# Value columns projected in the combination, and expert rows added to the residual by the gathers

### What does this kernel compute?

```python
def trunk_layer(x, ...):
    ...
    h = rms_norm(x, norm1_g) * (1.0 + sc1) + sh1
    qa, ia, fza, fzb, ga, qg, kg, vg, qw, kw, vw = split_proj(h @ w_in)
    ...
    x = x + g1 * (jnp.concatenate([o_a, o_g, o_w], axis=-1) @ w_out)
    h = rms_norm(x, norm2_g) * (1.0 + sc2) + sh2
    x = x + g2 * moe(h, router_w, router_b, w_gate_up, w_down)   # two experts of 16 for each token
    return x, new

# after both layers
y_prompt, y_sample = rms_norm(xp, final_g), rms_norm(xs, final_g)
```

### Which lines change?

In the combination, all first rows are gathered before all second rows, each gather adds to `x` in the transfer, and the second gather of a tile is issued after its first has landed. VectorE's two adds for each tile go, and so does the buffer `yab`; the squares wait for the gathers themselves. In the first layer, TensorE projects the next layer's value columns of tile t-1 after the turns of tile t (and the last tile's behind all turns) into PSUM banks 6, 7 and 5. The second layer's projection leaves its five `ia` items out; ScalarE copies the values from PSUM to `va` before the gates' evacuations, and the second turn of the attention heads, which writes bank 5, waits for that copy.

```diff
+        def values_ahead(t):
+            return PS[:, 5, 0:AW] if t == NT - 1 else PS[:, 6 + t // 2, AW * (t % 2):AW * (t % 2) + AW]
...
-            items = ([("ia", t) for t in range(NT)] + [(kind, t) for t in range(NT) for kind in ("glob", "win")]
+            items = (([("ia", t) for t in range(NT)] if layer == 0 else []) + [(kind, t) for t in range(NT) for kind in ("glob", "win")]
...
+                        if m == 1 and layer > 0:
+                            pe.wait_ge(s_vie, 1)
...
+                    if layer > 0:
+                        act.wait_ge(s_via, NT)
+                        for t in range(NT):
+                            last = act.activation(va[:, t, :], values_ahead(t), ACT.Copy)
+                        last.then_inc(s_vie, 1)
...
-                    for t in range(NT):
-                        for cc in range(2):
-                            pool.indirect_dma_start(out=yab[:, t, cc, :], out_offset=None, in_=y_dram,
-                                                    in_offset=bass.IndirectOffsetOnAxis(slot_i[:, cc, t:t + 1], 0))\
-                                .then_inc(s_cg[t], 16)
+                    for cc in range(2):
+                        for t in range(NT):
+                            if cc:
+                                pool.wait_ge(s_cg[t], 16)
+                            pool.indirect_dma_start(out=x[:, t, :], out_offset=None, in_=y_dram,
+                                                    in_offset=bass.IndirectOffsetOnAxis(slot_i[:, cc, t:t + 1], 0),
+                                                    compute_op=ALU.add).then_inc(s_cg[t], 16)
...
+                    def next_values(t):
+                        pe.wait_ge(s_eva, t + 1)
+                        pe.wait_ge(s_ev, t + 1)
+                        if t == 0:
+                            pe.wait_ge(s_win[B_QI], 16)
+                        for k in range(KC):
+                            ins = pe.matmul(values_ahead(t), hT[:, k, col(t)], wblk[:, B_QI, k, AW:2 * AW],
+                                            start=(k == 0), stop=(k == KC - 1), skip_group_check=True)
+                        ins.then_inc(s_via, 1)
...
                             for k in range(KC):
                                 ins = pe.transpose(PS[:, 2 * (t % 2) + k // 4, col(k % 4)], xn_next[:, t, col(k)], ident)
                             ins.then_inc(s_tr, 1)
+                            if t >= 1:
+                                next_values(t - 1)
+                        next_values(NT - 1)
...
-                            act.wait_ge(s_cm, 2 * t + 2)
+                            act.wait_ge(s_cg[t], 32)
                             act.activation(xn_next[:, t, :], x[:, t, :], ACT.Square, scale=1.0 / 32,
                                            accum_out=ss[:, t:t + 1]).then_inc(s_sq, 1)
...
-                        if i < NT:
-                            ya, yb = yab[:, i, 0, :], yab[:, i, 1, :]
-                            dve.wait_ge(s_cg[i], 32)
-                            dve.tensor_tensor(ya, ya, yb, ALU.add).then_inc(s_cm, 1)
-                            dve.wait_ge(s_cm, 2 * i + 1)
-                            dve.tensor_tensor(x[:, i, :], x[:, i, :], ya, ALU.add).then_inc(s_cm, 1)
```

More of the change, by code:

```diff
@@ L230, in program @@
         tt[0] = e0
-        yab = carve2(2 * NT * D).rearrange("p (t c n) -> p t c n", t=NT, c=2)
+        carve2(2 * NT * D)
         xn_next = carve2(NT * D).rearrange("p (t n) -> p t n", t=NT)
@@ L373, in clear @@
                 pool.sem_clear(layer_sems[n])
+        def values_ahead(t):
+            return PS[:, 5, 0:AW] if t == NT - 1 else PS[:, 6 + t // 2, AW * (t % 2):AW * (t % 2) + AW]
         for layer in range(DEPTH):
+            s_via = lsem("values_ahead")
             s_mv, s_w0, s_w1, s_w2, s_w3, s_w4 = (
@@ L546, in program @@
                                   "qk_vec", "qk_mean", "qk_rstd", "rotated", "z_turned", "turned_evac", "cache_turned", "cache_evac", "ctx_stored", "ctx_v_stored"))
-            s_hf = lsem("gates_multiplied")
+            s_hf, s_vie = lsem("gates_multiplied"), lsem("values_ahead_evac")
             if layer == 0:
@@ L1401, in program @@
             (s_ga0, s_ga1, s_ewg0, s_ewg1, s_ewd0, s_ewd1, s_ext, s_exe, s_eg, s_esg, s_et1, s_eh, s_etr, s_etc, s_ey, s_eye, s_eys0, s_eys1,
-             s_cg0, s_cg1, s_cg2, s_cg3, s_cg4, s_cm, s_all) = (
+             s_cg0, s_cg1, s_cg2, s_cg3, s_cg4, s_all) = (
                 lsem(n) for n in ("rows_gathered0", "rows_gathered1", "gate_up_load0", "gate_up_load1", "down_load0", "down_load1", "rows_turned2",
@@ L1406, in program @@
                                   "pair_gather0", "pair_gather1", "pair_gather2", "pair_gather3", "pair_gather4",
-                                  "combine_vec", "all_stored"))
+                                  "all_stored"))
             s_ga, s_ewg, s_ewd, s_eys = [s_ga0, s_ga1], [s_ewg0, s_ewg1], [s_ewd0, s_ewd1], [s_eys0, s_eys1]
```

### Where does the old version spend its time?

One profiled execution on the slowest core, in us unless ns is written; L12 is line 12 of the kernel. 1 busy time (PEld: TensorE's weight loads), 2 busy tenths in 40 slices (PEclk: granted clock), 3 DMA queues, 4 the chain that ended last, 5 costly groups with the idle time before them and its releaser, 6 DMA issues. The chain is left out here.

```text
span 1489.2 us, 18948 instructions
## 1 busy us (share of the span) xinstructions
PE 1298.7 (87%) x6682; PEld 781.2 (52%) x6683; DVE 633.4 (43%) x1312; ACT 348.3 (23%) x807; POOL 218.9 (15%) x197
## 2 busy tenths in 40 slices
PE   2999997799999899999659999779999966999980
PEld 1557754477744454544335776446775434454440
DVE  0111643677633523333351146257764343333335
ACT  3210002345511211111141000234552110111111
POOL 0000122531000011101020003064101001111004
PEclk9899999999999889999859999989999986999995
DMA  9610003547262689999452000353603224899945
GB/s 357 234 31 4 0 4 135 174 148 217 115 251 85 253 289 349 368 356 379 159 221 73 2 3 4 113 173 123 163 5 122 72 84 160 325 373 362 370 172 225
DMA packets 114570, 262.66 MB, mean 176 GB/s; under 512 B 10280, under 2 KB 19008, under 8 KB 114496
## 3 DMA queue, kind: packets, MB, share of 16 engines
q1 hardware_dynamic: 100816, 211.85, 40.4%
q0 software_dynamic: 8064, 29.36, 5.2%
q10 hardware_dynamic: 5616, 20.45, 3.4%
HBM read 230.38 MB, written 34.41 MB: 178 GB/s over the span
## 5 line engine op out<-in xcount | busy, mean ns | idle before, releaser
L1890 PE MATMUL PS<-W,T 128*128 128x512 f32 x544 | 243.2, 601 | 4.5 <-ACT T L1943 4.5
L1890 PEld LDWEIGHTS PS<-W,T 128*128 128x128 f32 x544 | 104.7, 193 | 136.1 <-issue 130.3
L667 PE MATMUL PS<-W,hT 128*128 128x384 f32 x320 | 129.8, 487 | 0.0
L1908 PE MATMUL PS<-W,T 128*128 128x512 f32 x272 | 125.9, 607 | 1.3 <-ACT T L1967 1.3
L2014 DVE TENSOR_TENSOR T<-PS,T 128x256 f32<-128x256 f32 x34 | 14.4, 425 | 217.4 <-ACT T L1954 217.4
L1522 PE MATMUL PS<-W 128*128 128x512 f32 x240 | 106.5, 594 | 0.0
L634 PE MATMUL PS<-hT,W 128*128 128x512 f32 x192 | 101.1, 609 | 0.0
L1450 POOL DMA_INDIRECT T<-h_rows,T x36 | 42.1, 1171 | 367.9 <-PE PS L1880 315.3
L1954 ACT ACTIVATE T<-PS 128x256 f32<-128x256 f32 x34 | 13.0, 383 | 312.2 <-PE PS L1890 312.2
L670 PEld LDWEIGHTS PS<-W,hT 128*128 128x128 f32 x320 | 60.9, 190 | 42.3
L1908 PEld LDWEIGHTS PS<-W,T 128*128 128x128 f32 x272 | 50.2, 195 | 52.7 <-issue 52.7
(11 more groups left out here) (287 smaller groups left out, 1989.2 us busy)
## 6 DMA issues: line engine op xcount, KB each, us to landing
W<-in_w_gate_up SPq DMA_DIRECT2D x34, 2048.0 KB, 12.9
W<-in_mod_w SPq DMA_DIRECT2D x19, 2048.0 KB, 8.2
W<-in_w_down SPq DMA_DIRECT2D x34, 1024.0 KB, 10.7
y_rows<-T ACTq DMA_DIRECT2D x34, 512.0 KB, 8.8
W<-in_w_in SPq DMA_DIRECT2D x8, 2048.0 KB, 14.9
T<-gate_lines SPq DMA_DIRECT2D x16, 512.0 KB, 7.1
y_rows<-cst SPq DMA_DIRECT2D x1, 7680.0 KB, 33.4
T<-in_mod_w SPq DMA_DIRECT2D x3, 2048.0 KB, 13.8
```

The costliest lines, as they stand in the source:

```text
L667: pe.matmul(out[:, 0:QW].rearrange("p (j v d) -> p j v d", v=KVH, j=G), lhsT, w[:, 0:QW].rearrange("p (v j d) -> p j v d", v=KVH, j=G), st ...
L1890: last = pe.matmul(PS[:, 2 + par, :], hgT[:, par, k, :], w[:, k, :], start=(k == 0), stop=(k == KC - 1))
L1908: last = pe.matmul(PS[:, 6 + b, :], haT[:, par, col(f)], w[:, f, col(b, 512)], start=(f == 0), stop=(f == 1))
```

### How fast was the old version?

| quantity | value |
|---|---|
| median of three runs | 1489.27 us |
| profiled execution, its own time | 1491.03 us |
| its span | 1489.2 us |
| TensorE matmul busy | 1298.7 us (87%) |
| VectorE busy | 633.4 us (43%) |
| ScalarE busy | 348.3 us (23%) |
| GpSimd busy | 218.9 us (15%) |
| mean granted TensorE clock | 0.94 |
| software DMA queue (the indirect transfers) | 8064 packets, 29.36 MB |

### What was expected?

Bound by short chains, not bandwidth alone, where the change acts; 4 to 5 us won in the first layer and 3 to 4 us at the end, less 1 to 2 us, give 1482 us, range 1473 to 1494.

### What happened to the run time?

New time over old: 1.007, so slower.

The changed kernel takes 1501.24 us, the median of four runs (1499.49 to 1501.72), against 1489.86 us for the kernel before beside it (1488.67 to 1491.21): a ratio of 1.007, with a 95% interval from 1.0055 to 1.0085. It is slower by 11 us; 1482 us was forecast. Its profiled span is 1499.5 us.

A forecast was written before the change was run, and what follows sets the result against it.

The forecast's parts named there:

- the price of the adding transfer: All gathers: 1.44 us each as for plain ones, plus 1 to 2 us in all for reading the destination, guessed.
- The other side: Accumulation doubles each gather's 1.44 us: end loses about 10 us, first layer hides it, about 1494 us; slower 0.19.
- the moved values: After the first layer: gates 15 us later, against 17.4 us of values and about 2 us saved; 4 to 5 won.
- The order of the gathers: First layer's combination: tile 0 complete after the sixth gather instead of the second, at 753 us against 749.8.
- The removed vector adds: End of the program: last gather lands at 1478 us, end comes near 1485.5 us, 3 to 4 us won.

### Why was the prediction wrong?

**Main cause.** The kernel became slower because a gather that adds to its destination holds the DMA queue about twice as long as a plain one. Ten plain gathers of 512 KB took 14.4 us of the 16 engines' time, ten adding ones 27.6 us, for the same packets and bytes. With the change complete except that the gathers were plain, in the same order and with the same waits, and VectorE did the adds, the kernel took 1486.2 us; with the adding gathers it took 1501.2 (beside them the kernel before took 1489.8 and 1489.9). That is 15.0 us, and the stages of the profiled executions agree: 7.1 us in the first combination and 7.6 in the second.

**The step that failed: the price of the adding transfer.** The prediction took 1.44 us for each gather from the plain ones, and put 1 to 2 us on the whole program for reading the destination, calling it a guess. That term was mis-sized: it measured 15.0 us in the time of the program, net of the vector adds that the transfers replace. In the first combination, the ten gathers hold the engines 13.2 us longer than plain ones. Two costs rose together: GpSimd needs 1.54 us, not 0.94, for one issue, and the engines need 2.76 us, not 1.44. The second binds, because the last adding gather was issued at 1479.44 us and its tile was read only at 1492.14, behind a full queue. With five of ten gathers adding, the queue was held for 21.2 us, between the two, and the time came to 1490.6 us, no change from before.

**The other side was named, with the right mechanism and too small a time.** The doubled transfer was the prediction's strongest opposite case, at 1494 us. It allowed for 10 us lost at the end of the program (measured: 8.2) and let the moved values hide the delay in the first layer. They hide little of it: the adding gathers lengthened the first combination by 10.3 us without the moved values (31.0 to 41.3) and still by 8.2 with them (40.7 to 48.9). The five value products and the turns between them are a chain of 20.6 us on TensorE that starts when tile 0 is whole, and tile 0 waits for the sixth gather. The values began 28.2 us after the first gather with adding transfers and 19.6 us with plain gathers in the old order, and the start of the gates moved with them, from 40.7 to 48.9 us. A chain that begins with the late data passes the delay on.

**The moved values: right in direction and about in size, though not term by term.** The prediction gave them 4 to 5 us: 17.4 us of values and 2 us of gates at the slow clock saved, against gates that start 15 us later, 3 of these because tile 0 is late by its new place in the order. With the new order and plain gathers the kernel took 1486.2 us, 3.6 less than the 1489.8 before; its profiled gates started 10.8 us later and the layer behind was 17.0 us shorter. With the old gathers the moved values alone brought 1483.4 us, 6.4 less, with gates 9.7 us later and a layer 19.9 us shorter. The 19.4 us to be saved lie within the 17.0 to 20.3 that four profiled kernels show, and one execution can't say more closely. What was wrong is the time that the values take in the new place. The prediction had 23.5 us from their start to the gates, with 4 us for slow matmuls; with the old gathers it was 21.1 us, and the first eight matmuls took 4.08 us against 3.62 for later ones. TensorE was granted 0.98 of its full clock, nearly the upper level of 2.4 GHz, over the values and turns, where the turns alone had run at 0.50, the lower level, until the gates.

**The order of the gathers: a small cost, as the prediction had it.** Tile 0 whole after the sixth gather instead of the second was expected to cost about 3 us in the first combination. With plain gathers, and the adds of the first rows done while the second rows came, it cost 1.1 us there and 0.7 us in the second. No run with plain gathers has the new order without those early adds.

**The removed vector adds: a faster chain that starts too late.** In the last combination before, VectorE was busy for 18.5 of the 22.8 us from its first add to the end, with two adds (2.45 us) and one scaling (1.27 us) for each tile, and the prediction expected 3 to 4 us there from an earlier last tile without adds. The squares of the first and the last tile before:

```profile
1468.96 1.06 ACT L1978 ACTIVATE T<-x 128x1024 f32<-128x1024 f32 x1 [9.46 <-DVE x L2037]
...
1481.91 1.06 ACT L1978 ACTIVATE T<-x 128x1024 f32<-128x1024 f32 x1 [2.50 <-DVE x L2037]
```

In the changed kernel the squares of the five tiles did come closer, 2.5 to 3.0 us apart instead of 2.6 to 3.65. But the first stood 19.8 us behind the first gather instead of 9.2, and the last 30.2 us behind it instead of 22.1. Those 8.1 us are the loss at the end; what follows the last square took 7.3 us before and 7.4 after.

**What adds up.** The moved values alone won 6.4 us by the timed medians, and the adding gathers alone lost 19.3 us (1509.1 against 1489.8); together that would be 13 us slower, and 11.4 were measured.

**What stays open.** The runs don't tell why the engines take twice the time, whether it is the second read, the addition or the way in which the packets are formed. The Trainium skill, "DMA: Bandwidth & Descriptors", says under "Rules for kernel authors" that an accumulating transfer reads its destination and writes it later; no run here separates that read.

### What carries over to other kernels?

An add moved into a transfer isn't free because an engine drops it: price it by a transfer that adds, at about twice the queue time of a plain one here, and ask whether the queue or the engine sets the pace where it lands. Work that is moved forward to fill an idle engine can pay even when its input comes late (the moved values won 6.4 us behind plain gathers and 7.9 behind adding ones, 1509.1 to 1501.2), but it passes most of a delay of its own input on. Time two independent halves of a change apart: here one was worth 6 us and the other cost 19.

### What did the runs show of the hardware that was not expected?

The adding gather is dearer in two places at once: 1.54 us instead of 0.94 on GpSimd for 128 rows of 4 KB, and some 200 instead of some 350 GB/s in the queue, with unchanged counts of packets and bytes, so the queue's byte counter doesn't show the extra work. And the matmuls that were moved between the turns ran almost at the full clock: 0.98 was granted over the 21.1 us of values and turns, against 0.50 in the 15.8 us of turns alone, so they cost less there than at the lower level. The gates gained as well: their first two records took 1.02 us behind the values and 1.92 behind the turns alone.
